# The modulation product of the second shift vector, in the output projection on DVE or in the attention on GpSimd

**Trace summary.** One profiled execution on the slowest core, in us unless ns is written; L12 is line 12 of the kernel. 1 busy time (PEld: TensorE's weight loads), 2 busy tenths in 40 slices (PEclk: granted clock), 3 DMA queues, 4 the chain that ended last, 5 costly groups with the idle time before them and its releaser, 6 DMA issues.

```text
span 740.8 us, 10806 instructions; the slowest of 8 cores (732.4 to 740.8 us)
## 1 busy us (share of the span) xinstructions
PE 605.8 (82%) x4074; PEld 562.5 (76%) x4074; DVE 473.7 (64%) x726; ACT 345.6 (47%) x581; POOL 411.2 (56%) x282
## 2 busy tenths in 40 slices
PE   0558898896889888878987815959699999999994
PEld 0348897885667677667987814959699999999994
DVE  3568879556487788762999995696536677420003
ACT  3248768345355466764432311615544343443431
POOL 0023766100878381245875930645678888877871
PEclk9977999999699999977998966979799999999998
DMA  7973731012233133004672530318846775555521
GB/s 205 280 223 117 227 96 63 12 45 75 88 101 100 57 87 128 1 0 153 207 236 87 175 109 1 114 30 257 282 161 207 239 218 176 189 165 158 176 79 57
DMA packets 34404, 99.67 MB, mean 135 GB/s; under 512 B 3904, under 2 KB 4928, under 8 KB 33856
## 3 DMA queue, kind: packets, MB, share of 16 engines
q1 hardware_dynamic: 32432, 95.22, 41.8%
q10 hardware_dynamic: 1920, 3.76, 1.5%
HBM read 97.33 MB, written 1.64 MB: 134 GB/s over the span
## 4 chain that ended last, share of the span: by engine, by line
PE 31%; DVE 17%; DMA 2%; issue 2%; ACT 1%; SPq 0%; DVEq 0%; ACTq 0%
PE ps L1368 30%; DVE mix_cacc L1495 11%; PE ps L1354 1%; DMA kept_rest_raw<-in_w_gu 1%; DVE kept_attn_attn L1500 1%; DMA kept_rest_raw<-in_w_glu 1%; DVE mix_y L1558 1%; DVE mix_cacc L1492 1%; DVE mix_tmp L1555 1%; DVE mix_final_final L1615 0%; DVE mix_macc_macc L1460 0%; DVE kept_a L1502 0%; DVE mix_u L1478 0%; DVE mix_over_hb L1549 0%; DVE mix_gate L1583 0%
## 5 line engine op out<-in xcount | busy, mean ns | idle before, releaser
L1257 POOL TENSOR_TENSOR kept_ring_wt<-kept_rest_raw,kept_ring_wt 128x1024 fp32r<-128x1024 f32 (+1 forms) x47 | 121.8, 2596 | 45.9 <-ACT kept_ring_wt L1273 45.8
L1368 PE MATMUL ps<-mix_h_h,kept_ring_wt 128*128 128x256 f32 x792 | 99.5, 287 | 6.3 <-DVE mix_h_h L1578 6.3
L1368 PEld LDWEIGHTS ps<-mix_h_h,kept_ring_wt 128*128 128x128 f32 x792 | 98.1, 196 | 7.0 <-issue 6.0
L1257 POOL TENSOR_TENSOR kept_ring_wt<-kept_ring_raw,kept_ring_wt 128x1024 fp32r<-128x1024 f32 (+1 forms) x32 | 78.3, 2451 | 26.6 <-ACT kept_ring_wt L1273 26.6
L1273 ACT ACTIVATE kept_ring_wt<-kept_rest_raw 128x1024 fp32r<-128x1024 f32 (+1 forms) x47 | 48.9, 1041 | 87.3 <-PE ps L1368 80.2
L250 POOL TENSOR_TENSOR latents_xs<-latents_xraw,latents_xs 128x1024 fp32r<-128x1024 f32 x16 | 38.4, 2405 | 77.8 <-ACT latents_xs L320 77.7
L1495 DVE SCALAR_TENSOR_TENSOR mix_cacc<-mix_u,kept_wdw,mix_cacc 128x256 f32<-128x256 f32 x120 | 79.8, 740 | 0.0
L1368 PE MATMUL ps<-kept_own_h,kept_ring_wt 128*128 128x256 f32 (+1 forms) x432 | 63.1, 311 | 10.5 <-DVE mix_u L1475 6.1
L1368 PEld LDWEIGHTS ps<-kept_own_h,kept_ring_wt 128*128 128x128 f32 x432 | 62.0, 207 | 11.1 <-issue 8.5
L434 PE MATMUL ps<-latents_wlat,latents_xs 128*128 128x288 f32 x384 | 59.9, 307 | 2.3 <-DVE latents_wlat L610 2.3
L1257 POOL TENSOR_TENSOR kept_rest_wt<-kept_rest_raw,kept_rest_wt 128x1024 fp32r<-128x1024 f32 (+1 forms) x17 | 40.6, 2390 | 36.1 <-ACT kept_rest_wt L1273 36.1
(11 more groups left out here) (219 smaller groups left out, 1359.8 us busy)
## 6 DMA issues: line engine op xcount, KB each, us to landing
kept_rest_raw<-in_w_gu SPq DMA_DIRECT2D x26, 512.0 KB, 4.6
kept_ring_raw<-in_w_gu SPq DMA_DIRECT2D x18, 512.0 KB, 4.4
latents_keys_wada<-in_w_ada SPq DMA_DIRECT2D x16, 512.0 KB, 8.0
latents_xraw<-in_x SPq DMA_DIRECT2D x16, 512.0 KB, 4.2
attend_ada_wada<-in_w_ada SPq DMA_DIRECT2D x32, 256.0 KB, 2.8
mix_wada_wada<-in_w_ada SPq DMA_DIRECT2D x16, 512.0 KB, 5.9
kept_rest_raw<-in_w_gate SPq DMA_DIRECT2D x10, 512.0 KB, 4.5
kept_rest_raw<-in_w_down SPq DMA_DIRECT2D x9, 512.0 KB, 4.1
```

What stands on the lines that cost most here:

```text
L1257: pool.tensor_tensor(wt[j % WT][:, 1, 0:tiles], raw[j % RAW][:, 0:tiles], wt[j % WT][:, 0, 0:tiles].bitcast(F32), ALU.subtract).then_inc(w ...
L1368: ins = pe.matmul(out_, wt[j % WT][:, s, f], moving(n, m), start=(first and n == 0 and s == m == 0), stop=(last and n == len(tiles) - 1 an ...
```

**Timings so far.**

- median of 3 runs: 742.47 us (741.6 to 742.77)
- span of the profiled execution, core 5 (slowest): 740.8 us
- spans of the other cores: 732.4 to 739.3 us
- mean granted clock, die 0 and die 1: 0.914 and 0.912
- busy: PE, DVE, POOL, ACT: 82%, 64%, 56%, 47%
- mean DMA rate: 135 GB/s
- chain that ended last: PE, DVE: 31%, 17% of the span

**Task.**

```python
mod = (c_act @ w_ada + b_ada)[:, None, :]
sh1, sc1, gt1, sh2, sc2, gt2 = jnp.split(mod, N_MOD, axis=-1)
h = rms_norm(x, g_mix) * (1 + sc1) + sh1
...
x = x + gt1 * (y @ w_out)
h = rms_norm(x, g_ffn) * (1 + sc2) + sh2
g, up = jnp.split(h @ w_gu, 2, axis=-1)
x = x + gt2 * ((jax.nn.silu(g) * up) @ w_down)
```

**Change tried.** The product for `sh2` goes from `mix`, where DVE accumulates 8 tiles of 1024 columns during the output projection, to `attend`, where GpSimd accumulates 16 tiles of 512 columns more behind those of `gt1` and `sc2`. The steps at which PE sums a group of columns are set anew, six in place of four. The tiles for `gt2` stay on DVE in the up stage.

```diff
-    PARTS, HALF, ADA_RING = (GT1, SC2), D // 2, 2
-    M_STEPS = {6: 0, 12: 1, 18: 2, 19: 3}
+    PARTS, HALF, ADA_RING = (GT1, SC2, SH2), D // 2, 2
+    M_STEPS = {5: 0, 8: 1, 11: 2, 14: 3, 17: 4, 19: 5}
...
-    PARTS = (SH2, GT2)
+    PARTS = (GT2,)
     MOD_STEPS = len(PARTS) * DT
-    step_job = [at_job["gate", DT + i] for i in range(4)] + [at_job["out", i] for i in range(4, DT)]
-    step_job += [at_job["up", 4 * i] for i in range(DT)]
+    step_job = [at_job["up", 4 * i] for i in range(DT)]
...
-                            act.wait_ge(mod_added, 1)
...
                     if job == ("down", 0, 1):
-                        mod_sums(1)
+                        mod_sums(0)
...
                         if i == DT - 1:
-                            mod_sums(0)
                             pe.wait_ge(x1_sq, DT)
...
                 for m in range(DT):
-
-                    modulate(1)
                     dve.wait_ge(job_done, at_job["out", m] + 1)
...
-                mod_add(0)
                 dve.wait_ge(f_std, 1)
...
-                mod_add(1)
-                dve.wait_ge(mod_added, 2)
+                mod_add(0)
+                dve.wait_ge(mod_added, 1)
```

**Outcome.** The kernel now needs 2.5% more time.

The changed kernel took 762.88 us (median of 4 runs, from 760.55) against 742.04 us before. The ratio is 1.0253, with a 95% interval of 1.0202 to 1.0304: slower by 2.5%, about 19 us. Some executions run with a lower granted clock on one or both dies (here the one of 775.8 us); all ratios leave them out, and no step times are read from a profile taken in one. The forecast was 750.3 us, between 745.5 and 754.5.

What follows compares the result with a forecast made beforehand. Attention was taken as bound by a chain of short steps on PE, DVE and ACT, the output projection by PE, then the norm. Sum: 742.5 + 9.8 (wait) - 2 (tail) = 750.3 us, between 745.5 and 754.5.

Steps and rivals of the forecast that it cites:

- PE stands still at step 19 until GpSimd is through: Attention: PE, reaching step 19 at 299.34 us, waits for GpSimd's last accumulator, ready at 309.2 us at the earliest; 9.8 us later.
- A little of the wait was to fall on step 17: Attention: column groups come every three steps, faster than GpSimd fills them, so PE waits partly at step 17; sum unchanged.
- The size of that wait, 6 groups of 20.4 us: Attention: GpSimd's 48 half products need 6 x 20.4 = 122.6 us, ending at 309.2 us; delay 9.8 us.
- The point where PE reached the last sum, taken from one core: Attention: PE reached step 19, where it takes the last accumulator, at 299.34 us in the profile before.
- The sums themselves cost nothing beyond the wait: Attention: the prediction adds only the 9.8 us wait and gives PE's six sums no cost of their own.
- GpSimd's longer work slows nothing else: Attention: the prediction has no term for GpSimd's 48 half products slowing other engines' work.
- PE's lower clock after the pause takes about what the other engines win back, 1 us: Attention after the pause: other engines win back perhaps 1 us, and PE's lower clock takes about as much.
- The output projection's tail gives back 1.5 to 3 us: Output projection's end: without PE's 1.84 us of sums, table load at about 524.3 instead of 525.82 us; 1.5, perhaps 3 us.
- an earlier weight conversion: Output projection's tail: ACT's conversion from 523.07 us holds back the last square; sums gone and weights earlier, some 0.5 us sooner.
- The strongest way to the other side: Attention: PE's later steps have slack to absorb the step 19 pause, leaving the tail's gain, about 740.5 us; faster 0.08.

**Why the prediction was wrong.**

The direction and the main mechanism were right; the size was less than half of what came, and one mechanism was missed.

The main cause of the measured outcome: in the attention PE's last sum over GpSimd's products waits for GpSimd. GpSimd needs 131.3 us for its 48 half products (mean of the cores), and in the kernel before PE took its last sum 111.4 us after GpSimd's start. So that sum, and all behind it, comes 20 us later, and the kernel took 762.88 us against 742.04. With that sum moved alone from step 19 to step 24, behind GpSimd's end, the kernel took 751.54 us, and its ratio to the kernel before fell from 1.0253 to 1.0088. The 6.5 us that stay are the second cause: the steps at which the other sums stand.

- **PE stands still at step 19 until GpSimd is through.** Right, and seen: 11.57 us on the slowest core, 9.2 us in the mean. A little of the wait was to fall on step 17: wrong, only the last sum waited for GpSimd.
- **The size of that wait, 6 groups of 20.4 us, so 122.6 us of work and 9.8 us of delay.** This is the step that failed. The price came from four groups, the last of which had begun with both its buffers filled, and which had all ended before the next stage's loads. The first five groups took 21.2 us each in the mean, 3.8 us more than forecast together, and the sixth 25.3 us, 4.9 more (27.8 on the slowest core). The sixth group's loads ran together with the weights and input rows of the next stage, and their median to landing was 4.4 in place of 2.8 us on the slowest core. Together 131.3 us, 8.7 more than forecast. With the loads of that last group left out, GpSimd took 122.8 us and the kernel 756.33 us, 7 us less. By the groups' lengths about half of what GpSimd won there was lateness, 25.3 less 21.2 us, and the rest what loads on time cost as well; the next stage's loads landed sooner too, after 5.5 and 4.4 us in place of 8.4 and 6.5. No run moved those other loads alone. With GpSimd at the forecast's length the kernel still lost 11.5 us (ratio 1.0154) where 7.8 were forecast, since on six of the eight cores PE now came to the sum after GpSimd was done; the step on the sums, below, says why.
- **The point where PE reached the last sum, taken from one core.** On that core it lay 112.8 us behind GpSimd's start, in the mean of all 111.4: 1.4 us more of delay.
- **The sums themselves cost nothing beyond the wait.** The forecast had no term for them, and this was missed. PE was 12.3 us behind at step 18 without having waited for GpSimd. The change puts five sums in steps that also expand keys; there three PSUM banks serve four users, and PE waits for DVE to read the first transpose of the same step, ahead of the next step's scores. On most cores its clock fell behind such waits as well (0.77 of full speed behind the sum of step 8 on the slowest core), which is the smaller part: a core that kept its full clock was still 10.8 us behind at step 18. With the last two groups of GpSimd's products left out and the sums in place the kernel took 751.88 us (ratio 1.0097); with the same sums at steps without keys 744.57 us (1.0001). And the kernel before with three of its own four sums moved into key steps, and no more, took 747.34 us (1.0059). In the changed kernel this loss lies inside the wait for GpSimd and is not added to it: GpSimd never waits for PE there, so a PE that came earlier would have waited longer. It is what is left once the wait is gone.
- **GpSimd's longer work slows nothing else.** This was taken for granted, and it held: with the last sum at step 24 the kernel took 751.54 us with all six groups done, and with the last two groups left out and nothing waiting for GpSimd 751.88 us; step 18 came 114.6 and 114.8 us after GpSimd's start. Single DVE operations do stretch beside GpSimd: an addition of 0.28 us took up to 1.05 us on core 4 of the changed kernel, and up to 0.77 us on that core before. The Trainium skill, SBUF — State Buffer, section "SBUF: two separate sides", states that a DVE operation with two SBUF inputs and a GpSimd operation that reads SBUF lock each other out of a shared pair of ports. The trace agrees for this addition, which has two such inputs: the operations right before and after it, which read one input from PSUM, never took over 0.42 and 0.28 us.
- **PE's lower clock after the pause takes about what the other engines win back, 1 us.** About right: from the start of PE's last sum to the end of its products over the values at step 20 the mean was 6.3 us in place of 4.8, and from there to the same point of step 26 33.7 in place of 34.6.
- **The output projection's tail gives back 1.5 to 3 us.** Mis-sized. It gave 0.4 us, and everything behind the attention's barrier 1.3 us. The 1.84 us of PE's sums had been beside ACT's work, not ahead of it: from the last square to the table load 1.77 us pass without them and 1.78 us passed with them, filled by ACT's own scaled copy and weight conversion. Nor had an earlier weight conversion held back the last square, as the forecast had it: the square began 0.57 us after DVE's last operation on `x` before and after the change.
- **The strongest way to the other side, that later steps absorb the pause.** They did not: from step 20 to step 26 they gave back only 0.9 us.

What stays open: whether all six products can be had in the attention without any loss. The one attempt, sums at 6, 12, 13, 18, 19 and 24, took 754.03 us, since GpSimd then waited 8.8 to 13.1 us for an accumulator and PE 2.7 to 9.9 us for GpSimd. With a third of the products left out and good places for the sums the kernel was level with the one before (ratio 1.0001, 0.9960 to 1.0041). Whether the 1.3 us won behind the attention paid for the two more sums can't be read from a difference so small. Nor is it shown how the cost of the places divides between waits and clock over all cores.

**What to carry to other kernels.**

An engine that works beside the critical chain has a deadline wherever the chain takes its result in program order. Add up its whole work, loads included, and hold it against the moment of the last taking, not against its idle share; and take the price of a load from the stretch in which the added loads will run, not from the one in which the old ones ran. Count the users of a ring of banks for each step before a small job is put there: where they are one more than the banks, the job waits for a reader of its own step, and its price is that wait, with what the clock loses behind it. And a matmul removed from the end of a stage gives nothing while another engine needs the same time for what it does there.

**What was not expected of the hardware.**

A job of 1.05 us on PE cost the chain far more than its own length, by its place: the interval from step 8 to step 9 went from 6.5 to 10.8 us in the mean, with a sum of 1.05 to 1.87 us in it. Part of it is the clock. On core 4 of the changed kernel PE stood 2.71 us before that sum, and the granted clock was 0.77 of full speed from 234 to 249 us, where it had been 1.00 from 216 to 232 us; on core 3 PE stood 1.77 us, the clock stayed at 1.00, and the interval was 8.2 us. The wait for GpSimd did the same: the eight matmuls behind it took 1.84 us, and 1.05 us in most other places. The rest of the attention on core 4 ran no slower for it, though: the clock was 0.78 from 319 to 362 us, and in the kernel before 0.79 from 296 to 338 us, over the same steps.

Two streams of loads slowed each other. On core 4 GpSimd's loads of 256 KB landed in 2.8 us (median) by themselves and 4.4 us beside the next stage's, and those took 8.4 and 6.5 us beside GpSimd's, 5.8 and 3.9 us in the kernel before.
